# First two modulation vectors from four 4 KB-row pieces, bias in columns, distance table in 16 copies

**Profile.** How to read it: one execution, slowest core, us unless ns; L and a number is a source line. 1 busy time by engine, 2 the same in 40 slices (tenths; PEclk the granted TensorE clock), 3 DMA queues, 4 the chain that set the end, 5 groups by cost and what they waited for, 6 DMA issues and landing times.

```text
span 1774.1 us, 19989 instructions
## 1 busy us (share of the span) xinstructions
PE 1552.8 (88%) x6670; PEld 1199.8 (68%) x6670; DVE 1422.3 (80%) x1055; ACT 991.5 (56%) x781; POOL 551.1 (31%) x275
## 2 busy tenths in 40 slices
PE   2499878679658999999999999999999999999960
PEld 1345534344447888888888888788888888888850
DVE  3412556666567999999999999999999999999957
ACT  1032121230046777777777777777777777777732
POOL 1000000010012434354435444454434434443422
PEclk7599878889769999999999999999999999999985
DMA  8801222320457899989999999988999899999925
GB/s 220 321 7 48 95 95 95 146 61 40 166 180 290 340 355 379 378 348 351 371 377 367 357 368 370 369 339 347 353 379 363 341 367 375 369 345 366 374 108 224
DMA packets 117111, 494.21 MB, mean 279 GB/s; under 512 B 14511, under 2 KB 34139, under 8 KB 82721
## 3 DMA queue, kind: packets, MB, share of 16 engines
q1 hardware_dynamic: 105772, 474.70, 69.3%
q0 software_dynamic: 9648, 16.80, 2.5%
q10 hardware_dynamic: 1668, 2.43, 1.0%
HBM read 488.11 MB, written 23.86 MB: 289 GB/s over the span
## 4 chain that ended last, share of the span: by engine, by line
PE 71%; DMA 12%; DVE 9%; issue 3%; POOL 2%; ACT 2%; POOLq 0%; SPq 0%; DVEq 0%; ACTq 0%
PE PS L672 29%; PE PS L684 20%; DMA XG<-h_dram,TOKC 5%; DMA ys<-Y,ROWC 5%; PE PS L476 5%; PE PS L630 3%; PE PS L482 2%; DMA MB<-in_w_mod 2%; PE PS L529 2%; PE PS L663 2%; PE PS L571 1%; DVE GT L981 1%; PE PS L705 1%; PE PS L691 1%; PE PS L541 1%
## 5 line engine op out<-in xcount | busy, mean ns | idle before, releaser
L1225 DVE TENSOR_TENSOR WL<-RINGB,WH 128x2048 fp32r<-128x2048 f32 x396 | 992.8, 2542 | 67.9 <-ACT WH L882 66.5
L882 ACT ACTIVATE WH<-RINGB 128x2048 fp32r<-128x2048 f32 x396 | 756.4, 1919 | 309.7 <-PE PS L672 211.2
L672 PE MATMUL PS<-WH,XH 128*128 128x512 f32 x1056 | 416.0, 394 | 7.9 <-DVE XL L1244 7.9
L672 PE MATMUL PS<-WL,XH 128*128 128x512 f32 x1056 | 412.8, 391 | 0.0
L672 PE MATMUL PS<-WH,XL 128*128 128x512 f32 x1056 | 412.5, 391 | 0.0
L1381 POOL TENSOR_TENSOR UC<-UC,GC 128x1024 f32<-128x1024 f32 x33 | 144.5, 4380 | 349.4 <-DVE UC L1234 339.2
L672 PEld LDWEIGHTS PS<-WH,XH 128*128 128x128 f32 x1056 | 199.5, 189 | 48.9 <-issue 5.8
L672 PEld LDWEIGHTS PS<-WL,XH 128*128 128x128 f32 x1056 | 199.2, 189 | 41.8
L672 PEld LDWEIGHTS PS<-WH,XL 128*128 128x128 f32 x1056 | 199.7, 189 | 40.4
L684 PE MATMUL PS<-WH,AH 128*128 128x512 f32 x528 | 209.4, 397 | 6.0 <-DVE AL L1239 6.0
L684 PE MATMUL PS<-WL,AH 128*128 128x512 f32 x528 | 206.4, 391 | 0.0
(11 more groups left out here) (240 smaller groups left out, 1456.8 us busy)
## 6 DMA issues: line engine op xcount, KB each, us to landing
RINGB<-in_w_gate_up SPq DMA_DIRECT2D x264, 1024.0 KB, 7.3
RINGB<-in_w_down SPq DMA_DIRECT2D x132, 1024.0 KB, 7.5
MB<-in_w_mod SPq DMA_DIRECT2D x16, 1024.0 KB, 5.2
WIN<-in_w_in SPq DMA_DIRECT2D x3, 3072.0 KB, 26.7
MB<-in_w_mod SPq DMA_DIRECT2D x4, 2048.0 KB, 21.6
GR<-ys SPq DMA_DIRECT2D x4, 2048.0 KB, 14.7
WOUT<-in_w_out SPq DMA_DIRECT2D x1, 4096.0 KB, 12.6
band_dram<-BANDS ACTq DMA_DIRECT2D x1, 2304.0 KB
```

Of the source, the lines that this page charges most:

```text
L672: mm = pe.matmul(PS[:, 2 + g, :], xs[:, k, :], ws[:, b, g * 512:(g + 1) * 512], start=(k == 0 and n == 0), stop=False, skip_group_check=True)
L882: act.activation(WH[:, b, :], RINGB[:, slot, :], ACT.Copy).then_inc(hi_done, 1)
L1225: v.tensor_tensor(WL[:, b, :], RINGB[:, slot, :], WH[:, b, :].bitcast(F32), ALU.subtract).then_inc(lo_done, 1)
```

**Timings so far.**

- median of 3 runs: 1767.08 us (1765.9 to 1768.94)
- the profiled execution's own time: 1775.8 us
- its span: 1774.1 us
- PE busy: 1552.8 us (88%)
- DVE busy: 1422.3 us (80%)
- ACT busy: 991.5 us (56%)
- POOL busy: 551.1 us (31%)
- chain that ended last, by engine: PE 71%, DMA 12%, DVE 9%, issue 3%
- DMA of the first weights in the chain (MB from w_mod): 2%

**Reference program.**

```python
c_act = jax.nn.silu(c)                                   # c: (1, 1024)
mod = (c_act @ w_mod[l] + b_mod[l])[:, None, :]          # w_mod: (1024, 6 * 1024)
sh1, sc1, gt1, sh2, sc2, gt2 = jnp.split(mod, 6, axis=-1)
h = rms_norm(x, g_norm_mix[l]) * (1.0 + sc1) + sh1       # x: (512, 1024)
x = x + gt1 * token_mixer(h, w_in[l], w_out[l], g_group[l], swa_sinks[l], rel_bias)
h = rms_norm(x, g_norm_ffn[l]) * (1.0 + sc2) + sh2
x = x + gt2 * moe_ffn(h, ...)                            # top 4 of 32 experts
return rms_norm(x, g_final)

# in token_mixer, sliding-window and MoBA heads:
bias = table[t5_bucket(dist)]                            # relative-position bias by distance
```

**Change tried.**

- The four chunks of the first two vectors become [128, 4, 1024] pieces: half of a partition's eight rows, all 1024 columns, 4 KB in one stretch of DRAM. Each has its own buffer (64 KB per partition in all, over space that the attention uses later). They are issued without a wait, two before X and two after it.
- Their bias is read as columns BSH and BSC and added to the summed columns; the first product overwrites the buffer, so these two buffers are neither zeroed nor given a bias row.
- VectorE adds up pieces 0 and 1, then norms X, then adds up pieces 2 and 3. Sixteen additions are 128x1024 instead of thirty-two of 128x512.
- ScalarE's first function waits for all four small columns (`c_in` at 64), of which three are issued behind the pieces and X.
- The distance table is written in 16 copies; BT is read in eight transfers of 16 partitions each.

```diff
--- before.py
+++ after.py
@@ -49,6 +49,7 @@
 ALPHA = 1.702
 MAX_TILES = T * TOPK // P + E - 1
 BAND = 384
+COPIES = 16
 
 SB_Q, SB_K, SB_V, SW_Q, SW_K, SW_V, MB_Q, MB_K, MB_V, IN_W = 0, 256, 512, 768, 1280, 1408, 1536, 1792, 2048, 2304
 
@@ -97,7 +98,7 @@
 
 def build(nc, x, c, w_in, w_out, g_mix, g_ffn, g_group, w_mod, b_mod, sinks, table, w_router, b_router,
           w_gate_up, b_gate_up, w_down, b_down, g_final, onehot, masks, out):
-    band_dram = nc.dram_tensor("band_dram", (12, P, BAND), F32, kind="Internal").ap()
+    band_dram = nc.dram_tensor("band_dram", (12, COPIES, BAND), F32, kind="Internal").ap()
     h2_dram = nc.dram_tensor("h2_dram", (T, D), F32, kind="Internal").ap()
     ys = nc.dram_tensor("ys", (T * TOPK, D), F32, kind="Internal").ap()
 
@@ -128,7 +129,7 @@
         UB2 = [at("UA2", 112, [P, 2048]), at("UB2", 120, [P, 2048])]
         ROW = {"sc2": at("SC2", 88, [P, D]), "sh2": at("SH2", 92, [P, D]),
                "gt1": at("GT1", 196, [P, D]), "gt2": at("GT2", 200, [P, D])}
-        MB = at("MB", 96, [P, 2, C, 512])
+        MBC = [at(f"MBC{n}", 96 + 16 * n, [P, C // 2, D]) for n in range(4)]
         QKT = at("QKT", 128, [P, 13, T])
         KSW = at("KSW", 192, [P, T])
         V = at("V", 154, [P, NT, 640])
@@ -224,7 +225,7 @@
             return SMALL[:, _o[0] - n:_o[0]]
 
         cT, cS, gmixc, ggrc = (small(C) for _ in range(4))
-        G1, SH1 = small(C), small(C)
+        G1, SH1, BSC, BSH = small(C), small(C), small(C), small(C)
         ss, rs = small(4), small(4)
         sinkb = small(8)
         farb = small(4)
@@ -242,7 +243,7 @@
         win_in = [sem(f"win_in{s}") for s in range(3)]
         swap_in = sem("swap_in")
         wout_in, wr_in, bias_in, misc_in = sem("wout_in"), sem("wr_in"), sem("bias_in"), sem("misc_in")
-        mod_in, row_in = [sem("mod_in0"), sem("mod_in1")], [sem("row_in0"), sem("row_in1")]
+        mod_in, row_in = [sem(f"mod_in{n}") for n in range(4)], [sem("row_in0"), sem("row_in1")]
         ones_kept = sem("ones_kept")
         x_back, group_sq, group_sums = sem("x_back"), sem("group_sq"), sem("group_sums")
         group_mean, group_roots, probs_scaled = sem("group_mean"), sem("group_roots"), sem("probs_scaled")
@@ -284,7 +285,7 @@
 
         x_v = x[0].rearrange("(t p) d -> p t d", p=P)
         out_v = out[0].rearrange("(t p) d -> p t d", p=P)
-        wmod_v = w_mod[0].rearrange("(p k) (v h n) -> v h p k n", p=P, v=6, h=2)
+        wmod_v = w_mod[0].rearrange("(p h k) (v n) -> v h p k n", p=P, h=2, v=6)
         wquarter_v = w_mod[0].rearrange("(p k) (v q n) -> v q p k n", p=P, v=6, q=4)
         bmod_v = b_mod[0].rearrange("(v a n) -> v a n", v=6, a=1)
         gu_v = w_gate_up.rearrange("l e (k p) n -> (l e) k p n", p=P)
@@ -339,22 +340,22 @@
         @block.sync
         def _(sp):
             sp.dma_start(cT, col8(c[0])).then_inc(c_in, 16)
+
+            def mod_chunk(n):
+                sp.dma_start(MBC[n][:], wmod_v[SUMS[n // 2][0], n % 2]).then_inc(mod_in[n], 16)
+
+            mod_chunk(0)
+            mod_chunk(1)
+            sp.dma_start(X[:], x_v).then_inc(x_in, 16)
+            mod_chunk(2)
+            mod_chunk(3)
             sp.dma_start(gmixc, col8(g_mix[0])).then_inc(c_in, 16)
-            sp.dma_start(X[:], x_v).then_inc(x_in, 16)
-
+            for v, bias in ((0, BSH), (1, BSC)):
+                sp.dma_start(bias, col8(b_mod[0][v * D:(v + 1) * D])).then_inc(c_in, 16)
             sp.wait_ge(zeroed, 1)
-            for v, buf in SUMS:
+            for v, buf in SUMS[2:]:
                 sp.dma_start(buf[0:1, :], bmod_v[v]).then_inc(mod_bias, 16)
 
-            def mod_chunk(n):
-
-                b = n % 2
-                if n >= 2:
-                    sp.wait_ge(mod_used, n - 1)
-                sp.dma_start(MB[:, b], wmod_v[SUMS[n // 2][0], n % 2]).then_inc(mod_in[b], 16)
-
-            for n in range(4):
-                mod_chunk(n)
             for part in range(3):
                 sp.dma_start(WIN[part][:], w_in[0].rearrange("(p k) n -> p k n", p=P)[:, :, part * PIECE:(part + 1) * PIECE]
                              ).then_inc(win_in[part], 16)
@@ -364,7 +365,9 @@
 
             sp.wait_ge(band_out, 16)
             sp.wait_ge(turned, C)
-            sp.dma_start(BT[:], bass.AP(band_dram.tensor, P - 1, [[BAND - 1, P], [P * BAND, 12], [1, 256]])).then_inc(band_in, 16)
+            for p0 in range(0, P, COPIES):
+                sp.dma_start(BT[p0:p0 + COPIES], bass.AP(band_dram.tensor, P - 1 - p0, [[BAND - 1, COPIES], [COPIES * BAND, 12], [1, 256]])
+                             ).then_inc(band_in, 16)
             sp.wait_ge(q_kept, kept_by(("qk", 8)))
             for p0 in (0, 64):
                 sp.dma_start(KSW[p0:p0 + 64, :], QKT[64 - p0:128 - p0, 8, :]).then_inc(swap_in, 16)
@@ -755,7 +758,7 @@
             act.dma_start(BANDH[:], onehot).then_inc(band_in, 16)
             act.dma_start(BANDT, table).then_inc(band_in, 16)
             act.dma_start(BANDM[:], masks).then_inc(band_in, 16)
-            act.wait_ge(c_in, 32)
+            act.wait_ge(c_in, 64)
             act.activation(sg, cT, ACT.Sigmoid).then_inc(roots, 1)
 
             def norm_sums(src, n, junk):
@@ -768,7 +771,7 @@
             act.wait_ge(x_in, 16)
             norm_sums(X, 1, XN)
             act.wait_ge(band_kept, 1)
-            act.dma_start(band_dram, BANDS[:].unsqueeze(1).broadcast_to([12, P, BAND])).then_inc(band_out, 16)
+            act.dma_start(band_dram, BANDS[:].unsqueeze(1).broadcast_to([12, COPIES, BAND])).then_inc(band_out, 16)
 
             def keep(job):
                 n = JOBS.index(job)
@@ -965,18 +968,34 @@
                 for t in range(NT):
                     v.tensor_scalar(dst[:, t, :], src[:, t, :], rs[:, t:t + 1], None, ALU.mult).then_inc(xn_ready, 1)
 
-            rows_normed(1, 1, 2, X, XN)
+            def add_cols(n):
+
+
+                buf = SUMS[n // 2][1]
+                v.wait_ge(mod_in[n], 16)
+                for j in range(C // 2):
+                    kk = n % 2 * (C // 2) + j
+                    if kk == 0:
+                        last = v.tensor_scalar(buf[:], MBC[n][:, j, :], cS[:, 0:1], None, ALU.mult)
+                    else:
+                        last = v.scalar_tensor_tensor(out=buf[:], in0=MBC[n][:, j, :], scalar=cS[:, kk:kk + 1],
+                                                      in1=buf[:], op0=ALU.mult, op1=ALU.add)
+                    if j < C // 2 - 1:
+                        step(last)
+                last.then_inc(mod_used, 1)
+                v.wait_ge(mod_used, n + 1)
+                if n % 2:
+                    v.sem_inc(summed, 1)
 
             def add_chunk(n):
 
 
                 m = n - 4
-                vec, part, width = (n // 2, n % 2, 512) if n < 4 else (2 + m // 4, m % 4, 256)
+                vec, part, width = 2 + m // 4, m % 4, 256
                 buf = SUMS[vec][1][:, part * width:(part + 1) * width]
-                w = (MB if n < 4 else MB2)[:, n % 2]
-                v.wait_ge((mod_in if n < 4 else row_in)[n % 2], 16 * ((n if n < 4 else m) // 2 + 1))
-                v.wait_ge(mod_bias, 16 * len(SUMS))
-                v.wait_ge(c_silu, 1)
+                w = MB2[:, n % 2]
+                v.wait_ge(row_in[n % 2], 16 * (m // 2 + 1))
+                v.wait_ge(mod_bias, 16 * len(ROWS))
                 for k in range(C):
                     last = v.scalar_tensor_tensor(out=buf, in0=w[:, k, :], scalar=cS[:, k:k + 1], in1=buf,
                                                   op0=ALU.mult, op1=ALU.add)
@@ -987,12 +1006,17 @@
                     v.wait_ge(mod_used, n + 1)
                     v.sem_inc(summed, 1)
 
-            for n in range(4):
-                add_chunk(n)
+            v.wait_ge(c_silu, 1)
+            add_cols(0)
+            add_cols(1)
+            rows_normed(1, 1, 2, X, XN)
+            add_cols(2)
+            add_cols(3)
 
             v.wait_ge(totals, 1)
-            v.tensor_copy(SH1, PS[:, 7, C:2 * C])
-            step(v.scalar_tensor_tensor(out=G1, in0=PS[:, 7, 0:C], scalar=1.0, in1=gmixc, op0=ALU.add, op1=ALU.mult))
+            v.tensor_tensor(SH1, PS[:, 7, C:2 * C], BSH, ALU.add)
+            step(v.scalar_tensor_tensor(out=G1, in0=PS[:, 7, 0:C], scalar=1.0, in1=BSC, op0=ALU.add, op1=ALU.add))
+            step(v.tensor_tensor(G1, G1, gmixc, ALU.mult))
             v.wait_ge(band_out, 16)
             for j in range(C):
                 v.wait_ge(turned, j + 1)
@@ -1017,7 +1041,7 @@
             for job in FIRST_JOBS:
                 keep(job)
 
-            v.wait_ge(band_in, 64)
+            v.wait_ge(band_in, 48 + 16 * P // COPIES)
             v.wait_ge(misc_in, 48)
 
             def first(u):
@@ -1298,7 +1322,7 @@
                 g.wait_ge(pool_step, done[0])
 
 
-            for _, buf in SUMS:
+            for _, buf in SUMS[2:]:
                 last = g.memset(buf[:], 0.0)
             last.then_inc(zeroed, 1)
```

**Outcome.** New time over old: 0.9945, so faster.

The kernel with the change takes 1758.66 us (median of 5 runs, 1755.74 to 1761.55) against 1767.08 us (5 runs, 1765.72 to 1768.94): ratio 0.9945, 95% interval 0.9932 to 0.9959, so 7 to 12 us faster by the ratio and 8.4 us by the medians. All medians and ratios here are of fast runs; one run of the kernel before on a second chip took 2835.06 us at a granted clock of 0.649 and is left out.

The account below looks back on a forecast made before the run. One chain of waits was taken to bound the kernel before the input projection; landing at 30 us, additions 20.5, silu and table 1, norming 4.5 end at about 56 us, 8.5 us earlier, plus 0.5 us clock: 1758 us, range 1752 to 1764.

Parts of the forecast that it names:

- The chain ahead of the input projection sets when everything behind begins: Before the input projection: one chain of waits binds; its last sum ends 8.5 us earlier, everything behind moving forward, lengths unchanged.
- The third chunk was slow because of the table's write, not for its rows: Third weight chunk, 26.87 us to land: slow because 128 table copies are written beside it; 173 GB/s against 377 GB/s.
- Nothing is added up until 10.5 MB are there, at 30 us: Start of VectorE's additions: silu(c) waits for small columns queued behind X and four pieces; 28 us at 377 GB/s, from 1.5 us.
- An addition of 1024 columns takes 1.27 us, sixteen some 20.5 us: VectorE's summing of the first two vectors: 1.27 us per addition, from 0.76 us for 512 columns and 0.50 us for 256.
- Norming X in between: VectorE's norming of X between the additions, counted as 4.5 us of the chain.
- The last sum ends at about 56 us: End of the sums before the input projection: about 56 us instead of 64.7 us, 8.5 us earlier.
- A higher clock gives back 0.5 us in the projection: TensorE idles less before HT, so a higher clock may give back 1 or 2 us; 0.5 us counted.
- The projection weights and BT are there in time: Loads behind the pieces: projection weights land before they are needed; BT's eight reads have some 30 us of room.
- takes away the chain's DMA wait and most of that write: Before the input projection: the change removes the chain's DMA wait and most of the table's write, adding one wait.
- the new wait for the small columns: Ahead of silu(c): small columns queue behind X and all four pieces, so additions start only at 30 us.
- The strongest way to a slower kernel: Small columns land near 40 us and later stages, paced by TensorE's clock, lose 6 us: 1771 us; slower with chance 0.05.

**Why the prediction was right, and where it was not.**

The main cause of the gain is the smaller write of the distance table, 16 copies in place of 128. In the kernel before, the long write ran beside the weights of the first two modulation vectors; with 16 copies alone the third chunk of them landed in 8.7 us instead of 26.87 us, and the kernel took 1752.02 us against 1766.3 us before, ratio 0.9912 (0.9884 to 0.994). With the other part alone, the pieces in their own buffers and the biases in columns, it took 1775.35 us, ratio 1.0051 (1.0034 to 1.0067), which is slower. The two together give 1758.66 us against 1767.08 us. So the change as made is a gain of some 14 us from the table, of which the other part gives about 6 us back. The 6 us are near the noise of the times, but the traces have them too: HT starts at 53.15 us with the table's part alone and at 59.79 us with both. What a part is worth depends on the other: the pieces cost 9.1 us with 128 copies and 6.6 us with 16. The way of the gain differs too: with the pieces the write is asked for only at 41 to 42 us, after their weights have landed, and what 16 copies then spare is the wait of HT for the end of the write (17 us with 128).

Medians, and the start of HT in the profiled execution (the kernel before took 1767.08 us beside the change as made and 1766.3 us beside the others):

| first two vectors | table 128 copies | table 16 copies |
|---|---|---|
| as before | 1767.08 us, HT at 69.07 us | 1752.02 us, HT at 53.15 us |
| pieces, small columns last | 1775.35 us, HT at 75.61 us | 1758.66 us, HT at 59.79 us |
| pieces, small columns first | not run | 1744.0 us, HT at 43.94 us |

Point by point:

- *The chain ahead of the input projection sets when everything behind begins.* Right. HT started 9.3 us earlier and the medians moved by 8.4 us. In all variants the time followed the start of HT within 3 us: 15.9 us earlier gave 14.3 us, 6.5 us later cost 9.1 us, 25.1 us earlier gave 22.3 us.
- *The third chunk was slow because of the table's write, not for its rows.* Right, by two runs. With the table in 16 copies alone, and rows and buffers as before, the third chunk took 8.7 us instead of 26.87 us; with the pieces read in 2 KB rows the rate was 413 GB/s where 4 KB rows gave 416 GB/s.
- *Nothing is added up until 10.5 MB are there, at 30 us.* Right in time: the last small column landed at 30.95 us, VectorE began at 31.78 us. The rate in it was too low, 377 GB/s where 416 GB/s came: 377 GB/s was the mean from 60 to 80 us before, whose first 13 us already ran at 406 to 430 GB/s and whose last 6 us did not (BT's read, issued at 78.2 us, fell into them). From 0 to 10 us the rate was only 267 GB/s, and a small load takes 2.0 us by itself, which took the difference back. That the two errors cancelled is luck.
- *An addition of 1024 columns takes 1.27 us, sixteen some 20.5 us.* 1.285 us each, but the first of each vector, which has no second tensor to read, took 0.73 to 0.75 us. Both passes together, with their steps, took 20 us. Norming X in between took 3.5 us where 4.5 us was counted.
- *The last sum ends at about 56 us.* 55.2 us.
- *A higher clock gives back 0.5 us in the projection.* The first 64 matmuls of the projection took 16.25 us instead of 16.82 us. From 40 to 60 us the granted clock was 0.83 instead of 0.50 (0.50 is the lower of its two levels, 1.2 GHz); TensorE was busy for 12.57 us of that stretch, turning X and summing, where it had been idle.
- *The projection weights and BT are there in time.* Right; the chain has no wait for either.

The weak step is the sentence ahead of the sum, that the change "takes away the chain's DMA wait and most of that write", as two gains side by side. The sum holds for both together, but it hides that the smaller write by itself brings the start of HT forward by 15.9 us, and that the new wait for the small columns, put down as one term of the landing time, costs more than buffers of their own gain (15.9 us against 9.2 us of the start of HT). With three 4 KB loads moved ahead of the pieces the same kernel took 1744.0 us: the wait is worth some 15 us. The total was right since it was summed along the new chain; a statement of which part brings the gain would have been wrong had it named the pieces.

The strongest way to a slower kernel was put as small columns at 40 us. They came at 31 us, so it did not occur.

What stays open: between the start of HT and the expert loop the profiled executions differ by up to 6 us (422.2 to 428.0 us) with no change to that code. The granted clock of the stretches there differs too (0.81 to 0.88 from 300 to 400 us), but no run here isolates it. Why a write from 12 partitions leaves the loads beside it alone for its first 8 us and slows them afterwards is open too.

**What to carry to other kernels.**

Before splitting or buffering a slow load, look at what moves beside it: a write of 2.3 MB from few partitions, off the chain itself, tripled the time of a load that was on it (26.87 against 8.7 us). When a wait is widened to more loads, look at where each of them stands in its queue: a 4 KB load behind 10 MB is a 10 MB wait, and moving it forward cost nothing here. When a change has two parts, work out each alone along its own chain, since a right total says nothing of the parts.

**What the runs showed of the hardware that was not expected.**

- A write out of 12 partitions ran at 76 to 77 GB/s with the DMA engines about two thirds busy. Beside the weight chunks of the kernel before, the total was 173 GB/s from 20 to 40 us, half of it the write; beside the projection weights of the kernel with pieces and 128 copies it was still 415 GB/s for the first 8 us and 263 GB/s for the next 7 us. The same 2304 KB from 96 partitions landed in 17.2 us, with 403 GB/s in total from 40 to 60 us.
- One core read at 416 GB/s over 20 us, with 2 KB rows at 412 GB/s.
- With three transfers of 2 MB queued ahead, the next three issues on the SP queue took 4.3 to 4.9 us each instead of 0.43 us, so that small loads were not only served late but asked for late (at 12 to 18 us).
- A float32 addition with a column scalar took 0.50, 0.76 and 1.285 us for 256, 512 and 1024 columns; the product alone, with one tensor read, took 0.73 us for 1024.
